# First loads in two quarters and a half, fewer warm-up products, and the row scales' products one column block later

**Trace summary.** One profiled execution on the slowest core, in us unless ns is written; L12 is line 12 of the kernel. 1 busy time (PEld: TensorE's weight loads), 2 busy tenths in 40 slices (PEclk: granted clock), 3 DMA queues, 4 the chain that ended last, 5 costly groups with the idle time before them and its releaser, 6 DMA issues.

```text
span 1257.5 us, 20550 instructions
## 1 busy us (share of the span) xinstructions
PE 989.9 (79%) x8905; PEld 605.8 (48%) x8905; DVE 333.9 (27%) x992; ACT 178.9 (14%) x393; POOL 18.4 (1%) x20
## 2 busy tenths in 40 slices
PE   9999999757666665666999999999767566665666
PEld 6667466424232423333888775465424233433333
DVE  4895351101010110102747553251101010101101
ACT  2315130000000000001224552030000000000000
POOL 0121000000000000000000000000000000000000
PEclk9999999979798889989999999999979888888889
DMA  9931599999999999999944536679999999999997
GB/s 379 416 136 67 226 393 428 432 427 437 425 433 428 435 430 434 427 429 424 408 170 168 184 151 268 267 282 429 433 426 436 426 430 430 436 430 432 425 429 330
DMA packets 27743, 458.90 MB, mean 365 GB/s; under 512 B 3088, under 2 KB 3888, under 8 KB 6448
## 3 DMA queue, kind: packets, MB, share of 16 engines
q1 hardware_dynamic: 26496, 453.99, 85.8%
q10 hardware_dynamic: 1200, 4.23, 1.0%
HBM read 457.13 MB, written 1.08 MB: 364 GB/s over the span
## 4 chain that ended last, share of the span: by engine, by line
PE 66%; another core or an unknown queue 16%; DMA 8%; DVE 3%; issue 1%; ACT 1%; SPq 0%; DVEq 0%
PE bank L714 22%; PE bank L822 11%; PE bank L733 9%; DMA extra<-in_moe_pairs 8%; PE bank L745 5%; PE bank L924 4%; PE bank L686 4%; PE bank L620 2%; PE bank L721 2%; PE bank L444 1%; PE bank L881 1%; PE bank L583 1%; PE bank L665 1%; PE bank L652 1%
## 5 line engine op out<-in xcount | busy, mean ns | idle before, releaser
L714 PE MATMUL bank<-ring,xT 128*32 128x256 f32 x3072 | 235.0, 459 | 138.5 <-DMA ring<-in_moe_pairs 138.5
L714 PEld LDWEIGHTS bank<-ring,xT 128*32 128x32 f32 x3072 | 104.4, 125 | 244.4 <-DMA ring<-in_moe_pairs 153.5
L822 PE MATMUL bank<-h,ring 128*128 128x256 f32 x576 | 130.1, 382 | 0.0
L733 PE MATMUL bank<-extra,gates_ 128*32 128x256 f32 x1536 | 95.9, 395 | 38.0 <-DMA extra<-in_moe_lone 30.4
L822 PEld LDWEIGHTS bank<-h,ring 128*128 128x128 f32 x576 | 107.4, 190 | 16.5 <-issue 2.9
L714 PE MATMUL bank<-extra,xT 128*32 128x256 f32 x1024 | 78.4, 454 | 43.9 <-DMA extra<-in_moe_pairs 43.9
L1606 DVE COPY gates_<-bank 128x128 f32<-128x128 f32 x64 | 18.7, 292 | 289.6 <-PE bank L721 289.6
L733 PEld LDWEIGHTS bank<-extra,gates_ 128*32 128x32 f32 x1536 | 50.7, 112 | 75.6 <-DMA extra<-in_moe_lone 40.2
L1094 ACT ACTIVATE hT<-bank 128x128 f32<-128x128 f32 x64 | 17.8, 278 | 479.6 <-PE bank L714 479.6
L745 PE MATMUL bank<-xT,gates_ 128*128 128x256 f32 x256 | 69.3, 402 | 3.8 <-DVE xT L1609 2.2
L714 PEld LDWEIGHTS bank<-extra,xT 128*32 128x32 f32 x1024 | 33.7, 123 | 79.3 <-DMA extra<-in_moe_pairs 49.9
(11 more groups left out here) (312 smaller groups left out, 902.3 us busy)
## 6 DMA issues: line engine op xcount, KB each, us to landing
ring<-in_moe_pairs SPq DMA_DIRECT2D x36, 4096.0 KB, 52.5
extra<-in_moe_lone SPq DMA_DIRECT2D x48, 2048.0 KB, 54.9
ring<-in_moe_pairs SPq DMA_DIRECT2D x24, 2048.0 KB, 10.3
extra<-in_moe_pairs SPq DMA_DIRECT2D x12, 4096.0 KB, 52.4
ring<-in_moe_lone SPq DMA_DIRECT2D x16, 2048.0 KB, 56.2
ring<-in_od_in_units SPq DMA_DIRECT2D x10, 2048.0 KB, 26.5
extra<-in_moe_pairs SPq DMA_DIRECT2D x8, 2048.0 KB, 17.5
ring<-in_ev_in_units SPq DMA_DIRECT2D x5, 2048.0 KB, 26.5
```

Of the source, the lines that this page charges most:

```text
L714: last = mm(bank[4 + e % 2][32 * j:32 * j + 32, 0:256], xT[:, 4 * part + k, CAP * e:CAP * e + CAP], w[:, k, :, 256 * (j // 2) + j % 2:256 ...
L733: last = mm(bank[6 + q % 2][32 * e:32 * e + 32, 256 * (q // 2):256 * (q // 2) + 256], heT[:, e, CAP * j:CAP * j + CAP], w[:, e, j, :], sta ...
L822: last = mm(o, w[:, k, P * q:P * q + P], (h2 if u else hT)[:, k, :], start=(k == 0), stop=(k == KT - 1))
```

**Timings so far.**

| what | value |
|---|---|
| time, median of three runs | 1258.7 us |
| the profiled execution, span | 1257.5 us |
| TensorE products busy | 989.9 us (79%) |
| VectorE busy | 333.9 us (27%) |
| ScalarE busy | 178.9 us (14%) |
| HBM traffic over the span | 364 GB/s |
| granted TensorE clock, 0 to 140 us | 1.00 of full speed |
| TensorE's wait before the row scales' products | 0.39 us |
| chain that ended last, shares | PE 66%, unknown queue 16%, DMA 8%, DVE 3% |

**Task.**

```python
for layer in range(DEPTH):
    h = rmsnorm(x, mix_norm[layer])
    if layer % 2 == 0:
        x = x + even_mixer(h, ev_w_in[i], ...)   # proj = h @ w_in, then a gated recurrence and sparse attention
    else:
        x = x + odd_mixer(h, od_w_in[i], ...)
    h = rmsnorm(x, ffn_norm[layer])
    x = x + hier_moe(h, ...)                     # 32 experts, 2 of one group for each row
```

**Modification.** Unit 0 and x_cols are loaded in three parts of the contraction's blocks, 0 to 1, 2 to 3 and 4 to 7, instead of two halves: two more transfers, the same bytes. TensorE, VectorE and ScalarE wait by part. The warm-up has 10 products instead of 13. The row scales' products, which stood behind the first two of unit 1's four column blocks, stand behind the third.

```diff
--- before.py
+++ after.py
@@ -59,6 +59,7 @@
 
 
 
+OPENING = ((0, 2), (2, 4), (4, 8))
 BATCHES = [(0, list(range(8))), (1, [0, 1, 4, 5]), (1, [2, 3, 6, 7])]
 
 PE_ORDER = [("half", (5, 0)), ("level", 0), ("half", (5, 1)), ("level", 1), ("turned", 0), ("level", 2), ("score", 0), ("half", (6, 0)),
@@ -259,7 +260,8 @@
         in_con = sem("in_con")
         cu_in = [sem(f"cu_in{b}") for b in range(2)]
         sums = nc.dram_tensor("sums", [8, 4 * S], f32).ap()
-        in_first, in_second, in_unit, in_small, in_x, ones_ok = (sem(n) for n in ("in_first", "in_second", "in_unit", "in_small", "in_x", "ones_ok"))
+        in_first, in_second, in_third, in_small, in_x, ones_ok = (sem(n) for n in ("in_first", "in_second", "in_third", "in_small", "in_x", "ones_ok"))
+        in_unit = [sem(f"in_unit{q}") for q in range(2)]
         
         full = [[sem(f"full{l}_{s}") for s in range(RING + EXTRA)] for l in range(2)]
         mixed = [sem("mixed0")]
@@ -360,12 +362,11 @@
                 sp.dma_start(pair_memory(layer, pair), pairw[layer, bass.ds(group, 1), pair, :, :, :].rearrange("g p w c -> (g p) (w c)")) \
                     .then_inc(full[layer][moe_slot(layer, 2 * pair)], 16)
 
-            cut = WORDS[0][0] // 2
+            row = WORDS[0][0] // KT
             sp.dma_start(small[:, 0:S_FG], A["small"][:, 0:S_FG]).then_inc(in_first, 16)
-            sp.dma_start(hT[:, 0:4, :], A["x_cols"][:, 0:4, :]).then_inc(in_first, 16)
-            sp.dma_start(ring[:, slot_of(0, 0), 0:cut], evin[0][:, 0:cut]).then_inc(in_unit, 16)
-            sp.dma_start(hT[:, 4:8, :], A["x_cols"][:, 4:8, :]).then_inc(in_second, 16)
-            sp.dma_start(ring[:, slot_of(0, 0), cut:2 * cut], evin[0][:, cut:2 * cut]).then_inc(full[0][slot_of(0, 0)], 16)
+            for (a, b), cols_in, unit_in in zip(OPENING, (in_first, in_second, in_third), (in_unit[0], in_unit[1], full[0][slot_of(0, 0)])):
+                sp.dma_start(hT[:, a:b, :], A["x_cols"][:, a:b, :]).then_inc(cols_in, 16)
+                sp.dma_start(ring[:, slot_of(0, 0), row * a:row * b], evin[0][:, row * a:row * b]).then_inc(unit_in, 16)
             mix_unit(0, 1)
             for t in range(NT):
                 sp.dma_start(x[:, t, :], A["x"][0, P * t:P * t + P, :]).then_inc(in_x, 16)
@@ -444,10 +445,10 @@
                     last = mm(bank[b][:, 0:n], hT[:, k, P * t:P * t + P], w[:, k, :], start=(k == 0), stop=(k == KT - 1))
                 return last
 
-            def cols_half(unit, c2, b):
+            def cols_half(unit, c2, b, which=(0, 1)):
 
                 w = wslot(0, unit, 512)
-                for c in (2 * c2, 2 * c2 + 1):
+                for c in (2 * c2 + c_ for c_ in which):
                     for k in range(KT):
                         last = mm(bank[b][:, 256 * (c % 2):256 * (c % 2) + 256], w[:, k, P * c:P * c + P],
                                   hT[:, k, :], start=(k == 0), stop=(k == KT - 1))
@@ -463,27 +464,28 @@
                         last.then_inc(rot_ps, 1)
 
             pe.wait_ge(ones_ok, 1)
-            turnover(7, 13)
+            turnover(7, 10)
             n0 = EVEN[0][1]
-            for half_ in range(2):
-                if half_:
+            for part, (a, b) in enumerate(OPENING):
+                if part == 2:
                     loaded(0, 0)
                 else:
-                    pe.wait_ge(in_unit, 16)
-                for t in range(NT):
-                    for k in range(4 * half_, 4 * half_ + 4):
+                    pe.wait_ge(in_unit[part], 16)
+                for t in range(NT):
+                    for k in range(a, b):
                         if t == 0:
-                            pe.wait_ge((hT_v, hT_a)[half_], k % 4 + 1)
+                            pe.wait_ge((hT_v, hT_a)[k // 4], k % 4 + 1)
                         last = mm(bank[t][:, 0:n0], hT[:, k, P * t:P * t + P], wslot(0, 0, n0)[:, k, :], start=(k == 0), stop=(k == KT - 1))
             last.then_inc(mixed[0], 1)
 
             loaded(0, 1)
             cols_half(1, 0, 2)
+            cols_half(1, 1, 3, (0,))
             pe.wait_ge(rw_ok, 3)
             for t in range(NT):
                 last = mm(bank[5][:, P * t:P * t + P], ones[:, 0:P], dg0[:, t, :], start=True, stop=True)
             last.then_inc(rs_ps, 1)
-            cols_half(1, 1, 3).then_inc(mixed[0], 1)
+            cols_half(1, 1, 3, (1,)).then_inc(mixed[0], 1)
 
             pe.wait_ge(in_con, 48)
             pe.wait_ge(rot_ok, 2)
@@ -970,7 +972,7 @@
             ch = Chain(act, ach)
 
             act.wait_ge(in_first, 32)
-            act.wait_ge(in_second, 16)
+            act.wait_ge(in_third, 16)
             for k in range(4, KT):
                 fn(hT[:, k, :], hT[:, k, :], ACT.Copy, scale=vT[:, V_MIX + k:V_MIX + k + 1]).then_inc(hT_a, 1)
             act.wait_ge(gate_in, 1)
@@ -1309,6 +1311,8 @@
             v_.memset(ones[:, :], 1.0).then_inc(ones_ok, 1)
             dve.wait_ge(in_first, 32)
             for k in range(4):
+                if k == 2:
+                    dve.wait_ge(in_second, 16)
                 ts(hT[:, k, :], hT[:, k, :], vT[:, V_MIX + k:V_MIX + k + 1], None, ALU.mult).then_inc(hT_v, 1)
 
             l0, l1 = vT[:, V_LB:V_LB + 4], vT[:, V_LB + 4:V_LB + 8]
```

**Forecast.** VectorE's chain from x's landing, then VectorE and ScalarE in turn, was taken to bound the kernel. TensorE's gain becomes waiting; x's shift of 0 to 0.3 us, less small change later, sums to about zero: 1258.6 us, between 1257.3 and 1259.8 us.

**Outcome.** New time over old: 1.0016, so close to no change.

The changed kernel takes 1261.2 us (median of 20 runs, 1259.76 to 1262.88); the kernel before, run beside it, 1258.88 us (20 runs, 1257.89 to 1261.02). The ratio is 1.0016, with a 95% interval of 1.001 to 1.0022: 1.3 to 2.8 us slower. The profiled execution's span went from 1257.5 to 1259.2 us.

A forecast was written before the change was run, and what follows sets the result against it.

The forecast's parts named there:

- What bounds the start: Opening to 87 us: VectorE's chain from x's landing at 17.72 us, not TensorE, sets the end; TensorE's 1.5 us become waiting.
- The shift of x's landing: Loads ahead of x: same bytes in two more transfers, estimated to land x 0 to 0.3 us later.
- way to slower: SyncE's queue: two extra issues, each some 0.47 us, delay the x loads in full and VectorE's chain with them: 1259.6 us.
- TensorE's gain in unit 0: Unit 0 on TensorE: starts once the first quarter lands, ends near 14.8 us, some 1.3 us earlier.

**Why the prediction was wrong.**

The change made the kernel slower by 2.0 us (ratio 1.0016, interval 1.001 to 1.0022; 1261.2 us), where 1258.6 us was forecast with a range up to 1259.8 us. The main cause is that the rows of x, which VectorE needs for the row scales, land 1.63 us later (VectorE starts at 19.35 instead of 17.72 us), because two more transfers stand among the first loads (unit 0 and x_cols), the opening, and that VectorE's chain from there sets the end. Without the split, the rest of the change left VectorE's start at 17.69 us. In the changed kernel the delay is still 1.65 us when TensorE waits for VectorE near 85 us, and 1.72 us at the first product of the experts. With the opening as before and x delayed by one more load of 648 KB right ahead of it, VectorE started 1.51 us later and the ratio was 1.0017 (1.0008 to 1.0026).

- **What bounds the start.** The prediction said that VectorE's chain from x's landing, not TensorE, sets the end, and that a gain of TensorE would become a longer wait near 84 us. This held. With everything of the change except the split of the loads, TensorE finished unit 1 0.62 us earlier, its wait for VectorE grew from 0.63 to 1.15 us, and the experts began at 171.33 us against 171.32 us.
- **The shift of x's landing: the step that failed.** The prediction put this term of its sum at 0 to 0.3 us from the unchanged number of bytes, and in its way to slower at the 0.94 us by which x's issue would move. It was 1.63 us, and 1.76 us in a second trace of the same kernel, although the issue moved by 1.03 us, about as priced. The price of a transfer in the opening was neither its bytes nor its issue: two transfers of 8 KB added to the kernel before, whose rows stayed as long as they were, moved x's issue by 0.74 us and its landing by 1.88 us; the split alone, without the rest of the change, moved the issue by 1.03 us and the landing by 0.70 us. In the changed kernel the opening moved 235 instead of 315 GB/s from 2 to 5 us, and what was missing by 9 us is worth 0.42 us. The rest is that one part of the loads fell behind: the last packet of unit 0 ended at 11.52 us instead of 10.01 us, and in the load ahead of x the last packet trailed nine tenths of the others by 1.54 us instead of 0.40 us.
- **TensorE's gain in unit 0.** The prediction had the first quarter landed by 5.6 us and unit 0 ended at 14.8 us, 1.3 us earlier. The quarter landed at 6.10 us, and the last four blocks of x_cols at 10.17 us instead of 8.58 us; behind them stood ScalarE's table load of 1.28 us, as foreseen, so unit 0 ended at 16.71 us, 0.55 us later than before, and unit 1 at 31.20 us where 29.5 us was forecast, although the wait of 0.39 us before the row scales' products went as foreseen. The step took the landings from the rows of the old queue and left out that the split makes all of them later, including that of the half that was not split.
- **The way to slower.** It was named rightly (x's rows late through two more issues, the whole VectorE chain behind them) and priced at 0.9 us from the length of the issues, so the range ended below the measured time.

What stays open: why two more transfers slow the opening and let one part trail; whether shorter rows would do so without more transfers (not tried); and why x was 0.70 us late with the split alone and 1.63 and 1.76 us in two traces of the change, since the first and the last of these were taken on different chips and with different warm-ups. The division of the 2.0 us is open as well: the split alone gave a ratio of 1.001 (1.0 to 1.0019) and the shorter warm-up with the moved products 1.0008 (0.9999 to 1.0017), so the times by themselves don't exclude that the second costs something after the experts begin.

**What to carry to other kernels.**

Price one more transfer in a saturated opening by what lands last behind it, not by its bytes or its issue time: here two more put the landing that counts off by 0.70 to 1.88 us, and the 1.88 us came from two of 8 KB. Before splitting a load so that an engine can start earlier, find which landing the critical chain begins with; here it was x, further down the queue, while TensorE's early start had a wait to fall into at 84 us. A split pays only if its consumer is on that chain, and even then the later parts have to be counted as later.

**What the runs showed of the hardware.**

- From 9 to 16 us all the kernels moved 426 to 430 GB/s, but from 2 to 5 us 315 (before), 235 (change) and 250 GB/s (two more transfers of 8 KB). The DMA engines' share was 1.01, 0.88 and 0.92 there, so a part of the loss is idle time, and in the change at a share of 1.01 from 5 to 9 us 355 GB/s was still below 427.
- Cutting the two first loads by partitions into halves of 64 gave less traffic than cutting them by columns: from 5 to 9 us 231 against 355 GB/s, both at a DMA share of 1.01. x landed 1.73 us late with the one cut and 1.63 and 1.76 us with the other.
- Where TensorE had idled 3.42 us before unit 0 (two more transfers of 8 KB), the granted clock was 0.50, the 1.2 GHz level, from 8 to 14 us and 1.00, the 2.4 GHz level, from 15 us on, and unit 0's 16 products took 11.67 instead of 8.99 us. Where it had idled 2.50 us (the cut by partitions), it was 0.50 from 10 to 13 us, and they took 10.68 us. Where it had idled 1.61 us (one more load of 648 KB ahead of x), it stayed at 1.00, and they took 8.99 us.
